# The last chunks of a gate matrix moved behind the expert rows, and all expert rows fetched whole

## The chip, the cores and the metric

The kernel runs on all 8 cores of one Trainium2 chip. Every core runs the same program on its own 32 of 256 tokens and shares nothing with the others but the memory that they read. The time is that of the slowest core, in microseconds (us) on the device, as a median of runs.

## The reference, cut to what matters

One encoder block: conditioning (adaLN), a Fourier mixer and a dilated attention, an output projection, and then a channel mixer that picks, for each token, 16 experts per head by product keys. The part around the change is the end of it:

```python
mod = (cond @ w_ada[i] + b_ada[i])[:, None, :]
shift1, scale1, gate1, shift2, scale2, gate2 = jnp.split(mod, 6, axis=-1)
...
h = _normalize(x) * (1.0 + scale2) + shift2
ffn = _peer(h, w_peer_q[i], peer_subkeys[i], peer_u[i], peer_v[i])
x = _layer_norm(DEEPNORM_ALPHA * x + (1.0 + gate2) * ffn, ln2_gain[i], ln2_bias[i])
...
ug = jnp.take(peer_u, ic, axis=0, mode='clip').astype(jnp.float32)
act = jax.nn.gelu(jnp.einsum('ced,cd->ce', ug, tc.astype(jnp.float32)), approximate=False)
vg = jnp.take(peer_v, ic, axis=0, mode='clip').astype(jnp.float32)
return jnp.einsum('ce,ced->cd', gc * act, vg)
```

`gate2` is one product of the conditioning vector with a 1024 x 1024 piece of `w_ada` (4 MB), and is needed only in the last line before the last layer norm. `ic` holds 8 heads x 16 = 128 expert ids per token; each names a row of 1024 floats in `peer_u` and one in `peer_v`.

## The kernel before, in words

A core's 32 tokens stand four times on the 128 partitions, once for each of four groups of two heads. A *column of experts* (number n of 32) is one id per partition: 128 rows of `peer_uv`, where u and v of an expert lie side by side, 8 KB together. One gather on GpSimd (L367) fetches a column: 1 MB. For each column VectorE multiplies the u half with the token's vector and sums (L752), ScalarE takes the GELU (L489), VectorE builds a selector matrix `wsel` (L755), and TensorE adds selector x v half to y in PSUM bank 2, in four products of 32 x 256 (L1054). There are 9 buffers for columns (`SLOTS`); the gather of column n waits for the products of column n - 9 (`pe_y`). From column 24 on TensorE also runs fillers whose result nobody reads (`KEEP`, L1059).

The last two columns (`LATE`) are fetched otherwise: their u halves by two gathers of 4 KB rows (L376), and then their v halves by two more (L380), by ids that VectorE doubles beforehand (`late_ids`, L734 and L735).

The ids come from a chain that starts at the end of the first layer norm: the query product (L1020), the sub-key scores (L1034), then rounds of maxima on VectorE. They are released in pieces (`IDS_AT`): column 0 first, at L723, then columns 1 to 7 (L710), and so on.

All weights come through one list on SyncE: pieces of 2 MB into 8 slots, in the order `range(16), PEERQ, PEERQ + 1, GATE2, GATE2 + 1`. So the two pieces of GATE2, each of four chunks of 128 rows, are the last thing in SyncE's queue, issued when the output projection is done (`pe_z`). TensorE multiplies them with the conditioning vector into bank 3 (`quad_product`, L920) ahead of its expert loop. At the end VectorE makes `gate2 = bank 3 + 1` and `x1 = ALPHA * x1` (L758, L759), waits for the last y, forms `hq = y * gate2` and `x1 + hq` (L763, L764), and runs the layer norm. Buffers of columns lie over slots 4 to 7; GATE2 uses slots 0 and 1, which nothing overwrites later.

Of the kernel before, what the change touches and what calls it, by code (L numbers as in the profile page):

```python
# [59 lines left out]
LATE = 2  # L60

KEEP = {**{n: (512, 512) for n in range(GATHERS - 8, GATHERS - 3)}, GATHERS - 3: (512,), GATHERS - 2: (128,),
        GATHERS - 1: (256,)}
# [4 lines left out]
def peer_encoder(nc, x, pack, rows, open_rows, in_bias, ada1, win, wmid, skt,  # L68
# [4 lines left out]
    with ExitStack() as ctx:  # L73
# [10 lines left out]
        def sem(name):  # L84
            return ctx.enter_context(nc.semaphore(name))
# [66 lines left out]
        late_ids = new("late_ids", 2 * LATE, i32)  # L152
# [71 lines left out]
        def mid3(n):  # L224
# [10 lines left out]
        in_late_v = [sem(f"in_late_v{n}") for n in range(LATE)]  # L235
# [26 lines left out]
        ids_ok, late_ok, topv_ok, gexp_ok, dot_ok, gelu_ok, wsel_ok, pe_y = (  # L262
            sem("ids_ok"), sem("late_ok"), sem("topv_ok"), sem("gexp_ok"), sem("dot_ok"), sem("gelu_ok"), sem("wsel_ok"), sem("pe_y"))
# [6 lines left out]
        def _(sp):  # L270
# [5 lines left out]
            for n in (*range(16), PEERQ, PEERQ + 1, GATE2, GATE2 + 1):  # L276
# [15 lines left out]
                elif n in WIN:  # L292
                    sp.dma_start(slot[:, 0:WEND], win[n // 2, :, 0:WEND]).then_inc(in_half[n // 2], 16)
                    sp.dma_start(slot[:, WEND:], win[n // 2, :, WEND:2 * WEND]).then_inc(in_piece[n], 16)
                elif n == PEERQ + 1:
                    sp.dma_start(slot[:, 0:2048], wmid[n - 8, :, 0:2048]).then_inc(in_half[4], 16)
                    sp.dma_start(slot[:, 2048:4096], wmid[n - 8, :, 2048:4096]).then_inc(in_piece[n], 16)
                else:
                    sp.dma_start(slot[:, 0:4096], wmid[n - 8, :, 0:4096]).then_inc(in_piece[n], 16)
# [9 lines left out]
        def _(pool):  # L309
# [51 lines left out]
            for n in range(GATHERS - LATE):  # L361
# [9 lines left out]
            half_rows = peer_uv.rearrange("e (two d) -> (e two) d", two=2)  # L371
            pool.wait_ge(late_ok, 1)
            for i in range(LATE):
                n = GATHERS - LATE + i
                pool.wait_ge(pe_y, n - SLOTS + 1)
                pool.indirect_dma_start(expert_u(n), None, half_rows,  # L376
                                        bass.IndirectOffsetOnAxis(ap=late_ids[:, i:i + 1], axis=0))\
                    .then_inc(in_expert[n % SLOTS], 16)
            for i in range(LATE):
                pool.indirect_dma_start(expert_v(GATHERS - LATE + i), None, half_rows,  # L380
                                        bass.IndirectOffsetOnAxis(ap=late_ids[:, LATE + i:LATE + i + 1], axis=0))\
                    .then_inc(in_late_v[i], 16)
# [111 lines left out]
        def _(dve):  # L494
# [238 lines left out]
            last_ids = ids[:, GATHERS - LATE:GATHERS]  # L733
            dve.tensor_scalar(late_ids[:, 0:LATE], last_ids, 2.0, None, ALU.mult)  # L734
            link(dve.tensor_scalar(late_ids[:, LATE:2 * LATE], last_ids, 2.0, 1.0, ALU.mult, ALU.add), late_ok)  # L735
# [21 lines left out]
            dve.wait_ge(pe_gate, 2)  # L757
            link(dve.tensor_scalar(gate2[:, :], bank(3, 0, QC), 1.0, None, ALU.add))  # L758
            link(dve.tensor_scalar(x1[:, :], x1[:, :], ALPHA, None, ALU.mult))  # L759
# [3 lines left out]
            link(dve.tensor_tensor(hq[:, :], bank(2, 0, QC), gate2[:, :], ALU.mult))  # L763
# [8 lines left out]
        def _(pe):  # L772
# [271 lines left out]
            quad_product(GATE2, by_cond, 3, 0, pe_gate, R_GATE2)  # L1044


            for n in range(GATHERS):
                pe.wait_ge(wsel_ok, n + 1)
                if n < GATHERS - LATE:
                    expert_in(pe, n)  # L1050
                else:
                    pe.wait_ge(in_late_v[n - GATHERS + LATE], 16)
# [4 lines left out]

                for width in KEEP.get(n, ()):
                    mm(bank(7, 0, width), ident, packed[:, 0:width], start=True, stop=True)  # L1059
# [99 lines left out]
```

## Time and profile before

| | us |
|---|---|
| median of 3 runs | 251.79 (249.81 to 252.22) |
| profiled execution, its own time | 250.79 |
| its span on the slowest core (core 6) | 248.9 |
| spans of all cores | 246.6 to 248.9 |
| TensorE busy | 165.7 (67%) |
| VectorE busy | 146.3 (59%) |
| GpSimd busy | 66.1 (27%) |
| bytes moved by DMA | 79.84 MB, mean 321 GB/s |

The span runs from the first to the last instruction of a core; the execution's own time is 1.9 us longer. The profile gives two DMA queues that matter: q1, filled by SyncE, with 46.06 MB, and q0, filled by GpSimd, with 33.56 MB. Both run on the same 16 DMA engines. "Share" is the time that packets took, as a share of these 16 engines' time. A landing is the moment at which the last engine of a transfer has reported.

### The profile page before, as it was taken

Reading aid. Unit: us, or ns where it says so; the run is one execution under the profiler, and the core shown is the slowest. Engines: PE = TensorE matmul, PEld = TensorE weight load, DVE = VectorE, ACT = ScalarE, POOL = GpSimd, SP = SyncE. Lnnn points to the kernel's source line nnn. Section 1 sums busy time; section 2 is a strip of 40 time slices with the busy share of each in tenths; the row PEclk is TensorE's granted clock in tenths of the full one; section 3 lists DMA queues with packets and bytes.
Section 4 is the critical chain, followed back from the end, with each engine's and each line's share of the span. In section 5 each row is a group of like instructions: output and inputs, shape, how many; then the busy total and the mean of one; then the engine's idle time right before and its main releaser. Section 6 shows DMA issues by size and latency. Waiting matters only on the chain.

```text
span 248.9 us, 3138 instructions; the slowest of 8 cores (246.6 to 248.9 us)
## 1 busy us (share of the span) xinstructions
PE 165.7 (67%) x1212; PEld 94.2 (38%) x1212; DVE 146.3 (59%) x339; ACT 49.4 (20%) x100; POOL 66.1 (27%) x78
## 2 busy tenths in 40 slices
PE   4936999789989398889978530365333333349963
PEld 2215987567767276457545210010000000013321
DVE  0248549789597817551621998886554364444564
ACT  2035424330513304351023000310000000000030
POOL 1587123160330700000000670254332223320000
PEclk9999999956979979799999875555555555557987
DMA  6999999999999999999999999999999999999950
GB/s 169 301 318 354 330 344 342 347 343 342 350 330 355 338 348 345 332 329 327 317 352 327 321 305 336 353 330 349 346 340 352 328 361 337 324 338 338 307 207 21
DMA packets 9120, 79.84 MB, mean 321 GB/s; under 512 B 1033, under 2 KB 1161, under 8 KB 1938
## 3 DMA queue, kind: packets, MB, share of 16 engines
q1 hardware_dynamic: 4192, 46.06, 55.1%
q0 software_dynamic: 4896, 33.56, 39.5%
q8 instruction: 9, 0.15, 0.3%
q10 hardware_dynamic: 18, 0.04, 0.1%
q14 instruction: 5, 0.04, 0.0%
HBM read 79.52 MB, written 0.13 MB: 320 GB/s over the span
## 4 chain that ended last, share of the span: by engine, by line
PE 34%; DMA 29%; DVE 23%; ACT 6%; issue 5%; POOLq 0%; POOL 0%; SPq 0%; DVEq 0%; ACTq 0%
DMA experts<-peer_uv,ids 17%; PE PS L864 11%; DMA experts<-peer_uv,late_ids 9%; PE PS L920 5%; DMA packed<-pack 3%; DVE experts L752 3%; PE PS L850 3%; DVE acc L541 2%; PE PS L1054 2%; PE PS L776 2%; PE PS L842 2%; ACT win_hi L417 2%; DVE ht L588 2%; PE PS L796 2%; PE PS L1020 1%
## 5 line engine op out<-in xcount | busy, mean ns | idle before, releaser
L1054 PE MATMUL PS<-experts,wsel 128*32 128x256 f32 x256 | 32.3, 594 | 52.4 <-DVE wsel L755 50.5
L752 DVE CUSTOM_DVE_ANT_0 experts<-experts,PS 128x1024 f32<-128x1024 f32 x32 | 39.0, 1219 | 27.5 <-DMA experts<-peer_uv,ids 27.0
L367 POOL DMA_INDIRECT experts<-peer_uv,ids x30 | 28.5, 949 | 96.5 <-DVE ids L723 51.6
L1054 PEld LDWEIGHTS PS<-experts,wsel 128*32 128x32 f32 x256 | 6.2, 135 | 79.7 <-DVE wsel L755 73.8
L355 POOL TENSOR_TENSOR win_lo<-slot,win_hi 128x1024 fp32r<-128x1024 f32 x8 | 19.6, 2447 | 42.0 <-ACT win_hi L417 41.9
L864 PE MATMUL PS<-win_hi,hT_hi 128*128 128x512 f32 x48 | 23.1, 481 | 6.4 <-DVE win_lo L547 3.8
L489 ACT ACTIVATE act_w<-dots 128x1 f32<-128x1 f32 x32 | 6.5, 203 | 77.0 <-DVE dots L752 77.0
L541 DVE SCALAR_TENSOR_TENSOR acc<-slot,csil,acc 128x512 f32<-128x512 f32 x28 | 21.1, 752 | 1.0
L864 PE MATMUL PS<-win_hi,hT_lo 128*128 128x512 f32 x48 | 21.6, 450 | 0.0
L864 PE MATMUL PS<-win_lo,hT_hi 128*128 128x512 f32 x48 | 21.5, 448 | 0.0
L920 PE MATMUL PS<-slot,csilr 128*32 128x256 f32 x256 | 18.4, 438 | 3.1 <-DMA slot<-wmid 3.1
L417 ACT ACTIVATE win_hi<-slot 128x1536 fp32r<-128x1536 f32 x8 | 11.8, 1476 | 26.2 <-DVE acc L541 26.2
L864 PEld LDWEIGHTS PS<-win_hi,hT_hi 128*128 128x128 f32 x48 | 10.7, 223 | 11.6 <-issue 9.5
L1059 PE MATMUL PS<-packed,ident 128*128 128x512 f32 (+2 forms) x26 | 14.9, 693 | 0.0
L755 DVE TENSOR_SCALAR wsel<-same,act_w,gate 128x32 f32<-128x32 f32 x32 | 9.6, 301 | 8.7 <-ACT act_w L489 8.7
L920 PEld LDWEIGHTS PS<-slot,csilr 128*32 128x32 f32 x256 | 8.7, 124 | 10.4 <-DMA slot<-wmid 3.5
L864 PEld LDWEIGHTS PS<-win_lo,hT_hi 128*128 128x128 f32 x48 | 10.9, 227 | 2.1
L864 PEld LDWEIGHTS PS<-win_hi,hT_lo 128*128 128x128 f32 x48 | 10.6, 221 | 2.7
L547 DVE TENSOR_TENSOR win_lo<-slot,win_hi 128x512 fp32r<-128x512 f32 x8 | 9.9, 1234 | 0.6 <-ACT win_hi L417 0.5
L1059 PEld LDWEIGHTS PS<-packed,ident 128*128 128x128 f32 x26 | 5.2, 229 | 7.3 <-issue 7.3
L788 PE MATMUL PS<-bias_row,ones 1*128 1x512 f32 (+1 forms) x8 | 5.5, 859 | 3.2 <-DMA bias_row<-in_bias 3.2
L776 PE MATMUL PS<-ident,hn 128*128 128x128 f32 x16 | 3.9, 428 | 5.0 <-DVE hn L519 3.2
(199 smaller groups left out, 221.2 us busy)
## 6 DMA issues: line engine op xcount, KB each, us to landing
slot<-wmid SPq DMA_DIRECT2D x11, 2048.0 KB, 18.1
slot<-win SPq DMA_DIRECT2D x8, 1280.0 KB, 33.0
slot<-ada SPq DMA_DIRECT2D x4, 2048.0 KB, 31.3
slot<-wmid SPq DMA_DIRECT2D x2, 1024.0 KB, 15.4
hn<-x SPq DMA_DIRECT2D x1, 768.0 KB, 6.9
skT<-skt SPq DMA_DIRECT2D x1, 512.0 KB, 17.5
experts<-peer_uv,ids POOLq DMA_INDIRECT x30, 21.6
packed<-pack SPq DMA_DIRECT2D x1, 308.0 KB, 7.2
```

The source lines that it names most:

```text
L355: pool.tensor_tensor(lo3[q][:, kk, c], win3[q][:, kk, c], hi3[q][:, kk, c].bitcast(f32), ALU.subtract).then_inc(wlo_pool, 1)
L367: pool.indirect_dma_start(expert(n), None, peer_uv, bass.IndirectOffsetOnAxis(ap=ids[:, n:n + 1], axis=0))\
L417: act.activation(hi3[q][:, kk, :], win3[q][:, kk, 0:2 * AW], ACT.Copy).then_inc(whi_ok, 1)
L541: link(dve.scalar_tensor_tensor(acc[:, :], w[:, k, :], csil[:, k:k + 1], acc[:, :], ALU.mult, ALU.add), acc_ok if k == KD - 1 else None)
L547: dve.tensor_tensor(lo3[q][:, kk, c], win3[q][:, kk, c], hi3[q][:, kk, c].bitcast(f32), ALU.subtract).then_inc(wlo_dve, 1)
L752: dve.tensor_tensor_reduce(out=u, in0=u, in1=PS[:, 2048:3072], scale=1.0, scalar=0.0, op0=ALU.mult, op1=ALU.add, accum_out=dots[:, n:n + 1 ...
L755: dve.tensor_scalar(wsel3[:, n, :], own, act_w[:, n:n + 1], gate[:, n:n + 1], ALU.mult, ALU.mult)\
L776: return pe.transpose(dst, src, ident)
L864: last = mm(bank(3 * t + n), h[:, k, tok], weights[:, kk, c], start=n == 2 and k == 0 and i == 0, stop=k == KD - 1 and i == 2, skip_group_ ...
L920: last = mm(quad(n, a, j), left(k), mid3(first + k // 4)[:, k % 4, QC * j:QC * j + QC], start=k == 0 and opening is None and not opened, s ...
L1054: last = mm(quad(2, 0, j), wsel3[:, n, :], expert_v(n)[:, QC * j:QC * j + QC], start=n == 0, stop=n == GATHERS - 1)
L1059: mm(bank(7, 0, width), ident, packed[:, 0:width], start=True, stop=True)
```

## The change

Three things change, and the bytes that are fetched stay the same.

1. All 32 columns are gathered whole, 8 KB per row. The four gathers of halves, their semaphores and the doubled ids go.
2. SyncE fetches of the second GATE2 piece only chunk 4 (the first of its four). Chunks 5, 6 and 7 are plain copies of 128 x 4 KB, issued by GpSimd behind the last gather. TensorE multiplies chunk 5 just ahead of the last column and chunks 6 and 7 behind it.
3. Since the gate is complete only after y, VectorE no longer forms `y * (1 + gate)`. It copies y (`tq`), adds it to `ALPHA * x1`, and then adds `bank 3 * tq`.

```diff
-LATE = 2
-
-KEEP = {**{n: (512, 512) for n in range(GATHERS - 8, GATHERS - 3)}, GATHERS - 3: (512,), GATHERS - 2: (128,),
-        GATHERS - 1: (256,)}
+LATE_GATE = 5
+
+KEEP = {**{n: (512, 512) for n in range(GATHERS - 8, GATHERS - 3)}, GATHERS - 3: (512,), GATHERS - 2: (128,)}
+KEEP_GATE = 256
...
+                elif n == GATE2 + 1:
+                    sp.dma_start(slot[:, 0:D], wmid[n - 8, :, 0:D]).then_inc(in_gate[4], 16)
...
-            for n in range(GATHERS - LATE):
+            for n in range(GATHERS):
...
-            half_rows = peer_uv.rearrange("e (two d) -> (e two) d", two=2)
-            pool.wait_ge(late_ok, 1)
-            for i in range(LATE):
-                n = GATHERS - LATE + i
-                pool.wait_ge(pe_y, n - SLOTS + 1)
-                pool.indirect_dma_start(expert_u(n), None, half_rows,
-                                        bass.IndirectOffsetOnAxis(ap=late_ids[:, i:i + 1], axis=0))\
-                    .then_inc(in_expert[n % SLOTS], 16)
-            for i in range(LATE):
-                pool.indirect_dma_start(expert_v(GATHERS - LATE + i), None, half_rows,
-                                        bass.IndirectOffsetOnAxis(ap=late_ids[:, LATE + i:LATE + i + 1], axis=0))\
-                    .then_inc(in_late_v[i], 16)
+            pool.wait_ge(pe_z, 1)
+            for k in range(LATE_GATE, KD):
+                c = slice(D * (k - 4), D * (k - 3))
+                pool.dma_start(piece[(GATE2 + 1) % 8][:, c], wmid[GATE2 + 1 - 8, :, c]).then_inc(in_gate[k], 16)
...
+
+
+            dve.wait_ge(pe_y, GATHERS)
+            link(dve.tensor_copy(tq[:, :], bank(2, 0, QC)))
+            link(dve.scalar_tensor_tensor(x1[:, :], x1[:, :], ALPHA, tq[:, :], ALU.mult, ALU.add))
             dve.wait_ge(pe_gate, 2)
-            link(dve.tensor_scalar(gate2[:, :], bank(3, 0, QC), 1.0, None, ALU.add))
-            link(dve.tensor_scalar(x1[:, :], x1[:, :], ALPHA, None, ALU.mult))
-
-
-            dve.wait_ge(pe_y, GATHERS)
-            link(dve.tensor_tensor(hq[:, :], bank(2, 0, QC), gate2[:, :], ALU.mult))
+            link(dve.tensor_tensor(hq[:, :], bank(3, 0, QC), tq[:, :], ALU.mult))
             link(dve.tensor_tensor(x1[:, :], x1[:, :], hq[:, :], ALU.add))
...
-            quad_product(GATE2, by_cond, 3, 0, pe_gate, R_GATE2)
-
+            quad_product(GATE2, by_cond, 3, 0, None, R_GATE2, chunks=range(4))
+
+            def gate_chunk(k):
+                pe.wait_ge(in_gate[k], 16)
+                for j in range(NJ):
+                    last = mm(quad(3, 0, j), by_cond(k), mid3(GATE2 + 1)[:, k % 4, QC * j:QC * j + QC], start=False,
+                              stop=k == KD - 1, skip_group_check=True)
+                return last
+
+            for k in range(4, LATE_GATE):
+                gate_chunk(k)
+
+            def keep_at_work(widths):
+
+                for width in widths:
+                    mm(bank(7, 0, width), ident, packed[:, 0:width], start=True, stop=True)
 
             for n in range(GATHERS):
+                if n == GATHERS - 1:
+                    gate_chunk(LATE_GATE)
                 pe.wait_ge(wsel_ok, n + 1)
-                if n < GATHERS - LATE:
-                    expert_in(pe, n)
-                else:
-                    pe.wait_ge(in_late_v[n - GATHERS + LATE], 16)
+                expert_in(pe, n)
                 for j in range(NJ):
                     last = mm(quad(2, 0, j), wsel3[:, n, :], expert_v(n)[:, QC * j:QC * j + QC],
                               start=n == 0, stop=n == GATHERS - 1)
                 last.then_inc(pe_y, 1)
-
-                for width in KEEP.get(n, ()):
-                    mm(bank(7, 0, width), ident, packed[:, 0:width], start=True, stop=True)
+                keep_at_work(KEEP.get(n, ()))
+            for k in range(LATE_GATE + 1, KD):
+                last = gate_chunk(k)
+            last.then_inc(pe_gate, 1)
+            keep_at_work((KEEP_GATE,))
             stats_of_quads(3)
```

How the instructions stand on TensorE at the end of the expert loop, before (L1054 is y, L1059 the filler, L995 the statistics of the last layer norm):

```order
L1054 MATMUL PS<-experts,wsel 32x256 x4
L1059 MATMUL PS<-packed,ident 128x512
L1054 MATMUL PS<-experts,wsel 32x256 x4
L1059 MATMUL PS<-packed,ident 128x128
L1054 MATMUL PS<-experts,wsel 32x256 x4
L1059 MATMUL PS<-packed,ident 128x256
L995 MATMUL PS<-stat_114,same 128x24
```

and in the changed kernel (L1058 is y, L1050 the filler, L1040 a chunk of the gate):

```order
L1058 MATMUL PS<-experts,wsel 32x256 x4
L1050 MATMUL PS<-packed,ident 128x512
L1058 MATMUL PS<-experts,wsel 32x256 x4
L1050 MATMUL PS<-packed,ident 128x128
L1040 MATMUL PS<-slot_50,csilr 32x256 x4
L1058 MATMUL PS<-experts,wsel 32x256 x4
L1040 MATMUL PS<-slot_50,csilr 32x256 x8
L1050 MATMUL PS<-packed,ident 128x256
L986 MATMUL PS<-stat_114,same 128x24
```

Four products of the gate came between the last two columns, and eight behind the last.

GpSimd's queue ends before with

```order
L355 TENSOR_TENSOR win_lo_65<-slot_52,win_hi_61 128x1024 x2
L355 TENSOR_TENSOR win_lo_66<-slot_54,win_hi_62 128x1024 x2
L355 TENSOR_TENSOR win_lo_67<-slot_56,win_hi_63 128x1024 x2
L367 DMA experts<-peer_uv,ids 128x2048 x30
L376 DMA experts<-peer_uv,late_ids 128x1024 x2
L380 DMA experts<-peer_uv,late_ids 128x1024 x2
```

and in the changed kernel with

```order
L357 TENSOR_TENSOR win_lo_65<-slot_52,win_hi_61 128x1024 x2
L357 TENSOR_TENSOR win_lo_66<-slot_54,win_hi_62 128x1024 x2
L357 TENSOR_TENSOR win_lo_67<-slot_56,win_hi_63 128x1024 x2
L369 DMA experts<-peer_uv,ids 128x2048 x32
L376 DMA slot_50<-wmid 128x1024 x3
```

Four gathers of halves have become two whole ones, and three plain copies into the GATE2 slot follow.

## Rows read from the trace of the kernel before

**Rows 1.** The page, the span in 40 slices: DMA share in tenths, GB/s.

```profile
DMA  6999999999999999999999999999999999999950
GB/s 169 301 318 354 330 344 342 347 343 342 350 330 355 338 348 345 332 329 327 317 352 327 321 305 336 353 330 349 346 340 352 328 361 337 324 338 338 307 207 21
```

**Rows 2.** The chain that ended last, core 6: start us, us, what.

```profile
185.73 24.33 DMA experts<-peer_uv,ids
```

**Rows 3.** Waits on core 6 from 150 us: total us, times, longest.

```profile
DVE experts L752 <- DMA experts<-peer_uv,ids: 27.0, 22, 2.3
```

**Rows 4.** Timeline of GpSimd, core 6: start us, us, instruction, idle before it.

```profile
137.31 1.16 POOL L367 DMA_INDIRECT experts<-peer_uv,ids  x1 [51.60 <-DVE ids L723]
139.89 0.95 POOL L367 DMA_INDIRECT experts<-peer_uv,ids  x1 [1.42 <-DVE ids L710]
...
159.61 0.93 POOL L367 DMA_INDIRECT experts<-peer_uv,ids  x1 [9.85 <-PE PS L1054]
...
219.01 0.94 POOL L380 DMA_INDIRECT experts<-peer_uv,late_ids  x1 [0.30 <-issue]
```

**Rows 5.** DMA queues, core 6, 138 to 142 us, then 139 to 140: packets, MB, share.

```profile
q0 software_dynamic: 62, 0.51, 40.6%
q1 hardware_dynamic: 55, 0.64, 40.5%
...
q1 hardware_dynamic: 17, 0.20, 46.4%
q0 software_dynamic: 1, 0.01, 8.3%
```

**Rows 6.** DMA totals: core 6 at 176:196, 233:237, 126:128 us; core 3 at 233:237.

```profile
DMA packets 949, 6.93 MB, mean 347 GB/s; under 512 B 103, under 2 KB 103, under 8 KB 103
...
DMA packets 285, 1.12 MB, mean 281 GB/s; under 512 B 33, under 2 KB 33, under 8 KB 263
...
DMA packets 138, 0.70 MB, mean 350 GB/s; under 512 B 18, under 2 KB 18, under 8 KB 111
...
DMA packets 352, 1.27 MB, mean 317 GB/s; under 512 B 42, under 2 KB 42, under 8 KB 352
```

**Rows 7.** First gather and queues in 136 to 142 us of core 0; first gather of core 4.

```profile
133.32 1.16 POOL L367 DMA_INDIRECT experts<-peer_uv,ids  x1 [45.76 <-DVE ids L723]
...
q0 software_dynamic: 152, 1.16, 54.0%
q1 hardware_dynamic: 67, 0.84, 39.0%
...
132.50 1.16 POOL L367 DMA_INDIRECT experts<-peer_uv,ids  x1 [45.75 <-DVE ids L723]
```

**Rows 8.** The end: landing after issue at L380; timeline core 6; then core 4.

```profile
DMA to landing us min/median/max: 22.5/22.5/22.5
...
239.03 1.22 DVE L752 CUSTOM_DVE_ANT_0 experts<-experts,PS 128x1024 f32<-128x1024 f32 x1 [0.31 <-DMA experts<-peer_uv,late_ids]
...
240.53 0.30 DVE L755 TENSOR_SCALAR wsel<-same,act_w,gate 128x32 f32<-128x32 f32 x1 [0.27 <-ACT act_w L489]
...
241.91 1.08 PE L1054 MATMUL PS<-experts,wsel 128*32 128x256 f32 x8
243.13 0.43 DVE L763 TENSOR_TENSOR hq<-PS,gate 128x256 f32<-128x256 f32 x1 [1.65 <-PE PS L1054]
...
239.24 1.08 PE L1054 MATMUL PS<-experts,wsel 128*32 128x256 f32 x8 [2.29 <-DMA experts<-peer_uv,late_ids]
...
240.97 1.08 PE L1054 MATMUL PS<-experts,wsel 128*32 128x256 f32 x8
```

**Rows 9.** Windows 238 to 240 us: core 6, then core 7; last columns clock, share, GB/s.

```profile
238.00:240.00 2.00, 0.51 (x2) 0.00 (x0) 1.42 (x4) 0.20 (x1) 0.00 (x0) 1.00 0.88 360
...
238.00:240.00 2.00, 1.22 (x9) 0.45 (x10) 1.60 (x5) 1.27 (x2) 0.00 (x0) 0.63 0.15 59
```

**Rows 10.** Span of core 4, mean granted clock.

```profile
core 4: 248.0 us, clock 0.803
```

More of the change, by code:

```diff
@@ L151, in peer_encoder @@
         key_id, ids, lead = new("key_id", 16), new("ids", 32, i32), new("lead", 2)
-        late_ids = new("late_ids", 2 * LATE, i32)
         gate, gsum, dots, act_w = new("gate", 32), new("gsum", 4), new("dots", 32), new("act_w", 32)
@@ L234, in peer_encoder @@
         in_expert = [sem(f"in_expert{n}") for n in range(SLOTS)]
-        in_late_v = [sem(f"in_late_v{n}") for n in range(LATE)]
+        in_gate = [sem(f"in_gate{k}") for k in range(KD)]
         stored = sem("stored")
@@ L261, in peer_encoder @@
             sem("pe_q2"), sem("q2_ok"), sem("pe_qpT"), sem("qpT_ok"), sem("pe_sub"), sem("pe_hrep"))
-        ids_ok, late_ok, topv_ok, gexp_ok, dot_ok, gelu_ok, wsel_ok, pe_y = (
-            sem("ids_ok"), sem("late_ok"), sem("topv_ok"), sem("gexp_ok"), sem("dot_ok"), sem("gelu_ok"), sem("wsel_ok"), sem("pe_y"))
+        ids_ok, topv_ok, gexp_ok, dot_ok, gelu_ok, wsel_ok, pe_y = (
+            sem("ids_ok"), sem("topv_ok"), sem("gexp_ok"), sem("dot_ok"), sem("gelu_ok"), sem("wsel_ok"), sem("pe_y"))
         final_ok = sem("final_ok")
@@ L732, in _ @@
                 experts_of(b, 8, tpos[:, 16 * b + 8:16 * b + 16], TOPK)
-            last_ids = ids[:, GATHERS - LATE:GATHERS]
-            dve.tensor_scalar(late_ids[:, 0:LATE], last_ids, 2.0, None, ALU.mult)
-            link(dve.tensor_scalar(late_ids[:, LATE:2 * LATE], last_ids, 2.0, 1.0, ALU.mult, ALU.add), late_ok)
             for b in range(2):
```

## Prediction

> **What bounds the kernel now.** I read the page's slices first. The DMA row stands at 9 from the second slice to the thirty-eighth and moves about 340 GB/s nearly all the way [rows 1]: from a few microseconds after the start until the last expert has landed, the transfers decide. The chain of waits says the same of the second half: after 150 us it consists of landings of expert rows, the longest piece of 24.33 us, and it ends in the last group of y matmuls and VectorE's layer norm [rows 2, 8]. Inside the loop VectorE does wait for landings (27.0 us in 22 waits), so its work per expert is not the limit [rows 3]. The bytes are the same in both kernels. So the time is: the bytes at their rate, plus every stretch in which DMA engines have nothing to do, plus what follows the last landing. The change touches all three, and I price them in that order.
>
> **Term 1, the hand-over from weights to experts.** Until the first expert ids are known, the only work for the DMA engines is SyncE's queue, and its last transfers are the two of GATE2. GpSimd issues the first gather at 137.31 us and the second at 139.89 on core 6, the core the profile was taken on [rows 4]. The queue rows give the hand-over: between 138 and 142 us SyncE's queue q1 held 40.5% of the engines' time and GpSimd's q0 40.6% [rows 5]. Averaged over 16 engines q1 therefore ended at 138 + 4 x 0.405 = 139.6, and q0 began at 142 - 4 x 0.406 = 140.4, which is 3.1 us after the issue of the first gather. Engines were already empty for 0.8 us: on this core the reserve was used up, and it was the gather that came late, since between 139 and 140 us q1 held only 46.4% and q0 had one packet [rows 5].
>
> The change takes three chunks of 128 x 4 KB, 1.57 MB, out of q1 ahead of this point. At the 347 GB/s of 176 to 196 us [rows 6] that is 4.5 us. q1 then ends at 135.1, the gather still begins at 140.4, and nothing else is in any queue: 5.3 us empty in place of 0.8, so **+4.5 us** on core 6, all of what was moved.
>
> The other cores issue their first gather earlier. Core 0: issue 133.32, core 4: 132.50 [rows 7]. On core 0 q1 held 39.0% of 136 to 142 and q0 54.0%: q1 ended at 138.3, q0 began at 138.8. Without the chunks q1 ends at 133.8, the gather can begin at 133.32 + 3.1 = 136.4, so 2.6 us are empty in place of 0.4: **+2.2**. Core 4 has its first gather 0.8 earlier, so its gap is shorter by as much, **+1.4** [rows 7]. The first bytes that can go to an expert come no sooner, because the chain to the ids does not touch the moved chunks. Bounds for the term: nothing (if most of the 3.1 us from issue to packets were a wait behind q1) and 4.5.
>
> What was hidden so far is the other side of this: the path of matmuls and selections to the ids had up to 4.5 us of cover from GATE2, and with the cover gone each microsecond by which a core's ids are late is paid.
>
> **Term 2, the rate of the last transfers.** The last two experts come as four gathers of 4 KB rows. Between 233 and 237 us they ran at 281 GB/s on core 6 and 317 on core 3, against 347 for 8 KB rows [rows 6]. 2.10 MB at 281 take 7.5 us, at 317 6.6, at 347 6.0. In the change 0.52 MB of this goes at the rate of 8 KB rows and 1.57 MB are again 4 KB rows, now plain ones. The only plain 4 KB rows in the trace (the sub-keys, in SyncE's queue, 126 to 128 us) went at 350 GB/s [rows 6]. If all goes at 347 the gain is 1.5 on core 6 and 0.6 on core 3; if the chunks stay at 281, it is a quarter, 0.4. I take **-0.9** on core 6 and **-0.5** on the others, the middles.
>
> The sub-keys are one transfer of 512 KB and ran at full rate among their neighbours. The Trainium skill (DMA: Bandwidth & Descriptors, rules for kernel authors) asks for at least 1 MiB per transfer, which speaks against three chunks of 512 KB; by its fixed 2.0 us for each, paid one after the other, the sum would be about 5 us more. The trace disagrees.
>
> **Term 3, after the last landing.** Now the last V half is issued at 219.01, lands 22.5 us later at 241.5, and its matmuls start at 241.91, held by the group before and the filler; they take 1.08, and VectorE starts at 243.13 [rows 8]. In the change the last landing is chunk 7, with one group of four products of the same shape behind it. The last expert lands 4.5 us earlier; its product (1.22), GELU and selector are over within 1.8 us (239.03 to 240.83 [rows 8]), then come chunk 5, y and chunk 6 at about 1.1 each, which ends just as chunk 7 lands. The new copy and the x1 sum on VectorE (0.43 each by the nearest row [rows 8]) fall before it, and behind it VectorE has the same two operations as now. So the start moves from 0.4 to about 0.1 us after the landing: **-0.3** on core 6. On core 4 the two groups are 1.73 us apart with no wait before the second [rows 8]; between 0 and 1.7 can be won, and I take **-0.6**. The id arithmetic for halves on VectorE goes too; it lies before the first column's product, when all 9 buffers are filled or under way (the tenth gather is not issued before 159.61), and gives nothing [rows 4].
>
> Edits I cost at nothing: the chunks' issue on GpSimd (the last gather now leaves about 22 us before its landing, and nobody waits for GpSimd afterwards), and the wait of TensorE for chunk 5 ahead of the last expert (chunk 5 lands 3 us before the last one; behind it only y of expert 31 is queued).
>
> **The sum.** Cores in step, largest gap: +2.2 - 0.5 - 0.6 = +1.1. Core 6: +4.5 - 0.9 - 0.3 = +3.3, less about 0.5 because a core that is late has the memory to itself at the end: in 238 to 240 us core 6 drew 360 GB/s at a share of 0.88 while core 7 drew 59 [rows 9], which is 409 at a full share, and the last 3 us at 409 in place of 347 save 0.5; so +2.8. In the profiled execution (250.79, span 248.9) this would give 248.0 + 1.1 = 249.1 for core 4 [rows 10], 251.7 for core 6, and 253.6 for the whole. That execution lies 1.0 under the median of the three runs, 251.79. How late the slowest core is in those runs the times don't show. Seven of eight cores here are in step, so I take the first sum as the likeliest for the median: 251.79 + 1.1 is 252.9; with the gap between core 0's and core 4's a little less, **252.8 us**.
>
> **The rivals.**
> - *A late core decides* (chance 0.26). One core of eight gets its ids 3 to 5 us after the rest, as core 6 did, and the lost cover shows in full. For it: core 6 is the slowest core, its first gather is 4 to 5 us behind cores 0 and 4 [rows 4, 7]. Against: a run whose cores are all in step pays only 1.1. It decides once a core's first gather is over 2.5 us later than the others'. Time: 251.79 + 2.8 = 254.6.
> - *The gap is filled and the end is shorter* (0.20). If the cores share the memory, bytes that one core does not take go to another, and the 2.2 of an in-step core shrinks to half, 1.1; with 1.5 from full rate at the end and the whole 1.7 of core 4's tail: -2.1, 249.7; with no gap left -3.2, 248.6. For it: the 360 GB/s of core 6 when alone. Against: all cores reach the gap within 2 us of each other, bar the late one, so they are empty together. The Trainium skill (DMA: Bandwidth & Descriptors, specifications) puts the limit at about 358 GB/s per core, from a stack that two cores share; by that rule a neighbour could take what is left. The trace's 340 per core agrees with it.
> - *GpSimd's plain copies don't stand behind the gathers* (0.02). Should they have a queue of their own, they interleave with the last gathers, the last expert lands last, and 1.8 for product and selector come behind it: about 254.7. The trace has no plain copy from GpSimd.
> - *Each chunk pays for itself* (0.02). If every chunk waits out the 3.1 us of the hand-over before its bytes, three take 9.3 us in place of 4.5: 252.8 + 4.8 = 257.6. Against: four gathers of 512 KB came behind each other at 281 GB/s and more, with share near full [rows 1, 6]. This is what the fixed cost on that page of the Trainium skill would do here if nothing overlapped it.
> - *The forecast*, 0.50, own range 250.6 to 254.2.
>
> **Numbers.** A measurement of this kernel tells about 1%, 2.5 us, from no change: faster is under 249.3, slower over 254.3. Faster: 0.13 of the second rival and 0.02 of the forecast's edge, 0.15. Slower: 0.20 of the first, 0.02 each of the third and fourth and 0.03 of the edge, 0.27. The rest, 0.58, is within. The range 249.4 to 255.2 leaves out the far ends of both rivals.
>
> **What would show it.** In the trace of the changed kernel DMA share should fall between about 134 and 137 us, with about 2 us of empty time on cores in step and 5 on a late one, with first gathers at unchanged times; the gathers' packets should begin 3.1 us after the first issue even with q1 empty. The last four landings should be expert 31, then chunks 5, 6, 7 some 1.5 us apart, with TensorE starting chunk 7's products 0.1 us after it lands. If the dip is absent, term 1 is wrong; if the first packets come 1.5 us after the issue, its size is; if the chunks run at 280 GB/s, term 2 shrinks to 0.4.

## The result, and the profile after

The changed kernel is slower. On the same chip its median is 253.62 us (251.44 to 257.96) against 250.44 (249.54 to 252.4) for the kernel before: a ratio of 1.0109, interval 1.0085 to 1.0132, or +2.7 us. On the 251.79 of the prediction that is 254.5; the forecast was 252.8, +1.0. The profiled execution took 255.12 us, its span 252.2 on core 4.

The page of the changed kernel, its slices in 40 steps (they answer to [rows 1]), the two queues that matter, and the chain that ended last:

```profile
DMA  6999999999999999999994799999999999999970
GB/s 167 294 321 344 339 339 344 348 337 354 345 348 340 344 351 330 317 346 311 331 351 162 220 296 329 334 356 327 330 344 355 350 344 343 337 356 330 314 313 21
...
q1 hardware_dynamic: 4192, 44.49, 52.6%
q0 software_dynamic: 5040, 35.13, 40.8%
...
219.09 26.28 DMA slot<-wmid
245.41 0.68 PE PS L1040 x8
```

The row of nines now has a hole at slices 22 and 23 (132 to 145 us of core 4): 162 and 220 GB/s. The 1.57 MB have gone from q1 to q0. The chain ends in the last chunk, and its products start 0.04 us after the landing (219.09 + 26.28 = 245.37).

The first gathers on GpSimd, for core 3, core 5 and core 4 (start us, us, instruction, idle before it and releaser):

```profile
133.37 1.22 POOL L369 DMA_INDIRECT experts<-peer_uv,ids  x1 [45.76 <-DVE ids L717]
...
132.47 1.22 POOL L369 DMA_INDIRECT experts<-peer_uv,ids  x1 [45.76 <-DVE ids L717]
...
137.50 1.22 POOL L369 DMA_INDIRECT experts<-peer_uv,ids  x1 [51.61 <-DVE ids L717]
```

They come when they came before: 132.5 to 133.5 us on seven cores (132.5 to 134.3 before), 137.5 on one (137.3 before). That one is core 4 here and was core 6 before [rows 4]; the idle time ahead of the gather, 51.61 and 51.60 us, is the same within 0.01 us. In what follows, a core whose first gather comes some 3 to 5 us after the others' is *late*, and the others are *in step*; cores 0 and 1, 2 and 3, and so on are neighbours, or a pair.

The hand-over by windows. The columns are window, length, busy time of the five engines (counts in brackets), TensorE's granted clock, DMA share, GB/s. First core 3 of the kernel before:

```profile
130.00:136.00 6.00, 4.25 (x74) 2.49 (x74) 4.77 (x27) 1.46 (x2) 2.00 (x2) 1.00 0.96 337
136.00:140.00 4.00, 0.00 (x0) 0.00 (x0) 3.73 (x15) 0.00 (x0) 2.92 (x5) 1.00 0.98 354
140.00:142.00 2.00, 0.89 (x12) 0.43 (x16) 1.83 (x11) 0.00 (x0) 1.73 (x2) 0.56 0.97 324
142.00:150.00 8.00, 2.75 (x28) 0.95 (x20) 7.35 (x37) 0.00 (x0) 2.02 (x3) 0.50 1.00 343
```

The same windows of the changed kernel: core 3 (in step), then core 4 (late), then core 5 (its neighbour):

```profile
130.00:136.00 6.00, 4.06 (x68) 2.56 (x72) 3.99 (x23) 1.71 (x3) 1.51 (x2) 1.00 0.81 249
136.00:140.00 4.00, 1.06 (x20) 0.39 (x12) 3.76 (x18) 0.00 (x0) 3.19 (x4) 1.00 0.99 309
140.00:142.00 2.00, 0.00 (x0) 0.00 (x0) 1.88 (x9) 0.00 (x0) 1.46 (x3) 0.71 0.88 193
142.00:150.00 8.00, 0.00 (x0) 0.00 (x0) 7.36 (x35) 0.00 (x0) 2.58 (x3) 0.50 1.00 314
...
136.00:140.00 4.00, 3.76 (x50) 2.09 (x48) 3.62 (x23) 0.39 (x1) 1.37 (x2) 1.00 0.06 8
140.00:142.00 2.00, 0.00 (x0) 0.00 (x0) 1.93 (x10) 0.00 (x0) 1.70 (x2) 0.98 0.69 164
142.00:150.00 8.00, 0.00 (x0) 0.00 (x0) 7.35 (x37) 0.00 (x0) 5.91 (x7) 0.50 0.99 316
...
136.00:140.00 4.00, 2.52 (x32) 0.96 (x24) 3.69 (x14) 0.00 (x0) 3.13 (x4) 0.57 1.02 401
140.00:142.00 2.00, 0.00 (x0) 0.00 (x0) 1.83 (x11) 0.00 (x0) 1.55 (x2) 0.50 0.97 385
142.00:150.00 8.00, 0.00 (x0) 0.00 (x0) 5.85 (x30) 0.00 (x0) 1.87 (x2) 0.50 0.99 341
```

Three things stand in these rows. **Core 4 stood empty**: 8 GB/s for 4 us. **Core 5 took what core 4 left**, 401 and 385 GB/s; it ends at 247.0, the earliest of all, and its last expert packet is over at 239.5 us. **Core 3 lost more than its idle time.** Add rate times length from 130 to 150 us: 6.83 MB before, 5.63 after, 1.20 MB less, which at the 340 GB/s of this kernel is 3.5 us. The share column, weighted by length, fell from 19.6 to 18.6 us: only 1.0 us of the 3.5 is emptiness. The other 2.5 us are packets that took longer while the engines were busy: 309, 193 and 314 GB/s at shares of 0.99, 0.88 and 1.00, for 354, 324 and 343 before.

The end on core 4, TensorE's groups (L1040 a chunk, L1058 y) and VectorE's first operation behind the last; then what the trace says of the chunks' copies (L376), on core 4:

```profile
242.91 0.64 PE L1040 MATMUL PS<-slot,csilr 128*32 128x256 f32 x8 [0.88 <-DMA slot<-wmid]
243.46 0.64 PE L1058 MATMUL PS<-experts,wsel 128*32 128x256 f32 x8
244.19 0.64 PE L1040 MATMUL PS<-slot,csilr 128*32 128x256 f32 x8
245.41 0.64 PE L1040 MATMUL PS<-slot,csilr 128*32 128x256 f32 x8 [0.59 <-DMA slot<-wmid]
246.19 0.42 DVE L754 TENSOR_TENSOR hq<-PS,tq 128x256 f32<-128x256 f32 x1 [1.14 <-PE PS L1040]
...
L376 POOL DMA_DIRECT2D slot<-wmid x3: 565/580/597, 218.0 to 219.1; - x3
DMA to landing us min/median/max: 24.9/25.6/26.3
```

The chunks land at 218.0 + 24.9 = 242.9 and 219.1 + 26.3 = 245.4, so 1.25 us apart. VectorE goes on 0.8 us after the last landing; before it was 1.6 (241.5 to 243.13 [rows 8]).

At the end core 4 was alone in its pair, since core 5 had finished. Its windows 240 to 242 and 242 to 244 us:

```profile
240.00:242.00 2.00, 1.03 (x10) 0.46 (x10) 1.03 (x4) 0.20 (x1) 0.00 (x0) 1.00 0.98 404
242.00:244.00 2.00, 1.12 (x17) 0.31 (x16) 1.14 (x3) 1.11 (x2) 0.00 (x0) 1.00 1.02 416
```

### The profile page after: what moved, and what is told of

Same layout as the page of the kernel before. It is cut to its first block, busy times and chain, and to the rows that moved or that the text cites. A ratio compares the mean times of both kernels' runs of the same rounds, so it can differ in the third digit from the quotient of the medians.

```text
span 252.2 us, 3136 instructions; the slowest of 8 cores (247.0 to 252.2 us)
## 1 busy us (share of the span) xinstructions
PE 163.7 (65%) x1212; PEld 93.3 (37%) x1212; DVE 146.1 (58%) x337; ACT 49.4 (20%) x100; POOL 66.2 (26%) x79
## 4 chain that ended last, share of the span: by engine, by line
PE 33%; DMA 31%; DVE 23%; ACT 6%; issue 4%; POOL 1%; SPq 0%; POOLq 0%; DVEq 0%; ACTq 0%
DMA experts<-peer_uv,ids 18%; PE PS L855 11%; DMA slot<-wmid 10%; PE PS L911 5%; DVE experts L743 3%; DMA packed<-pack 3%; PE PS L841 3%; DVE acc L535 2%; PE PS L767 2%; PE PS L833 2%; ACT win_hi L411 2%; DVE ht L582 2%; PE PS L787 1%; PE PS L1011 1%; PE PS L1058 1%
## 5 line engine op out<-in xcount | busy, mean ns | idle before, releaser
L1058 PE MATMUL PS<-experts,wsel 128*32 128x256 f32 x256 | 31.8, 586 | 58.5 <-DVE wsel L746 58.3
L369 POOL DMA_INDIRECT experts<-peer_uv,ids x32 | 30.6, 955 | 101.5 <-DVE ids L717 51.6
L1058 PEld LDWEIGHTS PS<-experts,wsel 128*32 128x32 f32 x256 | 6.2, 134 | 86.0 <-DVE wsel L746 84.5
L357 POOL TENSOR_TENSOR win_lo<-slot,win_hi 128x1024 fp32r<-128x1024 f32 x8 | 19.6, 2452 | 42.0 <-ACT win_hi L411 41.9
L911 PE MATMUL PS<-slot,csilr 128*32 128x256 f32 x224 | 15.0, 416 | 0.0
L1050 PE MATMUL PS<-packed,ident 128*128 128x512 f32 (+2 forms) x26 | 14.0, 658 | 0.0
L911 PEld LDWEIGHTS PS<-slot,csilr 128*32 128x32 f32 x224 | 7.4, 118 | 5.4 <-issue 2.0
L1050 PEld LDWEIGHTS PS<-packed,ident 128*128 128x128 f32 x26 | 4.8, 209 | 6.9 <-issue 6.9
```

The source lines that it names most:

```text
L357: pool.tensor_tensor(lo3[q][:, kk, c], win3[q][:, kk, c], hi3[q][:, kk, c].bitcast(f32), ALU.subtract).then_inc(wlo_pool, 1)
L369: pool.indirect_dma_start(expert(n), None, peer_uv, bass.IndirectOffsetOnAxis(ap=ids[:, n:n + 1], axis=0))\
L911: last = mm(quad(n, a, j), left(k), mid3(first + k // 4)[:, k % 4, QC * j:QC * j + QC], start=k == 0 and opening is None and not opened, s ...
L1058: last = mm(quad(2, 0, j), wsel3[:, n, :], expert_v(n)[:, QC * j:QC * j + QC], start=n == 0, stop=n == GATHERS - 1)
```

## The experiments

They ran on three chips. On the first (kernel before 254.59 us): whole rows alone, one chunk behind, two behind, and the cover put back. On the second (250.72): four chunks behind, the filled hole, the changed kernel once more, and halves then chunks. On the third (250.87): one half, both fillers, and rows in order. Every ratio is against the kernel before on the same chip, with its 95% interval; of the kernel before there is one trace, and tails and idle times are set beside that one. "Tail" is the time from the end of a core's last packet to the end of its span.

### How much does each part cost alone?

**Joint (whole) rows, nothing put behind.** All of GATE2 in SyncE's queue. The new end on VectorE (copy of y, sum, product, sum) stays.

```diff
-LATE_GATE = 5
+LATE_GATE = 8
...
-            pool.wait_ge(pe_z, 1)
-            for k in range(LATE_GATE, KD):
...
```

> All 32 columns in joint rows and the new end on VectorE, but all of GATE2 in SyncE's queue ahead of the experts, as before. Hand-over theory: the cover of GATE2 is whole again, so the DMA engines have no new gap at 134 to 140 us; the end is another 1.5 us behind the last landing, because the last column's product, GELU and selector (1.9 us) now follow it, less about 0.5 for full-rate rows: 250.4 + 1.0 = 251.4 us, between 250.6 and 252. Rival, that the loss lies in the joint rows or in the new end of TensorE and VectorE: it stays, 253 us or more.

Measured 1.0101 (1.0080 to 1.0123), +2.6 us: as much as the whole change, without any hole (share 0.06 to 0.23 us short per core between 130 and 146 us). The cost sits at the other end: the tail is 9.8 to 10.3 us, against 7.0 to 8.1 before. On core 4 the last expert landed, and then

```profile
244.65 1.22 DVE L739 CUSTOM_DVE_ANT_0 experts<-experts,PS 128x1024 f32<-128x1024 f32 x1 [0.91 <-DMA experts<-peer_uv,ids]
...
246.50 0.64 PE L1054 MATMUL PS<-experts,wsel 128*32 128x256 f32 x8 [1.65 <-DVE wsel L742]
...
247.21 0.42 DVE L747 COPY tq<-PS 128x256 f32<-128x256 f32 x1 [0.76 <-PE PS L1054]
...
248.12 0.42 DVE L750 TENSOR_TENSOR hq<-PS,tq 128x256 f32<-128x256 f32 x1
```

1.85 us pass before y may start. Then VectorE spends 0.91 us (247.21 to 248.12) on two operations that the kernel before does not have behind its last y: the copy and the first sum of the new end. In the changed kernel they run while the last chunks land. I had expected +1.0; the time is about that of the rival (the loss lies in joint rows or in the new end). So whole rows and the new end together cost 2.6 us, and the chunks behind the experts have to earn that back before they gain anything. Of the 2.4 us by which the mean tail is longer, 0.9 are those two operations, and the other 1.5 fall, by difference, to the whole rows; no run has whole rows with the old end for both columns.

**One chunk behind, and two.** LATE_GATE = 7 and 6; SyncE fetches the rest of the piece in one transfer.

```diff
-LATE_GATE = 5
+LATE_GATE = 7      # the second kernel: 6
...
-                    sp.dma_start(slot[:, 0:D], wmid[n - 8, :, 0:D]).then_inc(in_gate[4], 16)
+                    sp.dma_start(slot[:, 0:D * (LATE_GATE - 4)], wmid[n - 8, :, 0:D * (LATE_GATE - 4)]).then_inc(in_gate[4], 16)
```

> As the changed kernel, but only chunk 7 behind the gathers. Hand-over theory: 1.5 us of bytes are taken from the cover; cores in step had about 1.9 us to spare and lose nothing, a late core loses 1.5; the last column's chain then ends 0.4 us after the last landing: 250.4 + 0.5 to + 1.0, so 251.2 us. Rival (loss at the end, whatever the number of chunks): 253 us.

> As the changed kernel, but chunks 6 and 7 behind the gathers. Hand-over theory: 3.0 us are taken from the cover; cores in step lose 1.0, a late core 3.0; 250.4 + 1.5 to + 2.2, so 252.3 us, between one and three chunks. Rival (loss at the end): 253 us, as with three.

Measured 1.0053 (1.0029 to 1.0076) and 1.0023 (0.9994 to 1.0052). I had expected 251.2 and 252.3 us on a kernel before of 250.4, which is 1.003 and 1.008: the interval holds the first, and two chunks cost less than expected. The tail is 9.0 to 9.3 us with one chunk, 7.8 to 8.2 with two (7.2 on the late core); the idle time at the hand-over 0 to 0.5 us, but 2.16 on core 2 of the second kernel, whose first gather came at 138.06.

**Four behind.** LATE_GATE = 4, no GATE2 piece left in SyncE's queue but the first.

```diff
-LATE_GATE = 5
+LATE_GATE = 4
...
-            for n in (*range(16), PEERQ, PEERQ + 1, GATE2, GATE2 + 1):
+            for n in (*range(16), PEERQ, PEERQ + 1, GATE2):
```

> As the changed kernel with all four chunks of the second piece of GATE2 behind the gathers. Hand-over theory: another 1.5 us of cover gone on every core, and the end is no shorter, as three already hide the last column: 1.5 us above the changed kernel, ratio 1.016. Rival (loss not in the cover): as the changed kernel, 1.01 or less.

Measured 1.0168 (1.0117 to 1.0219), as expected, though the interval overlaps that of three chunks on the same chip (1.0065 to 1.0145). Idle time 1.9 to 5.2 us on cores in step and 6.8 and 7.0 on two late ones; the tail 6.9 to 7.3, hardly shorter than with three. Core 5's first window shows the hole, share 0.33:

```profile
130.00:136.00 6.00, 4.47 (x76) 2.58 (x76) 4.18 (x24) 1.67 (x2) 1.71 (x2) 1.00 0.33 127
```

With 0, 1, 2, 3 and 4 chunks behind, the ratios are 1.010, 1.005, 1.002, 1.011 and 1.017: a valley (the first three points from one chip, the others from others). Up to two, each chunk shortens the tail; beyond, it is short already (on the mean 7.2 and 7.4 us in the two profiles with three, 7.1 with four) and a further chunk mostly takes cover away. No point of it is shown to lie under 1: the kernel before has a tail of 7.6 us and the full cover.

### Is the missing cover the cause?

**The cover put back.** The changed kernel, in which SyncE fetches chunks 5 to 7 as well, so 1.57 MB are moved twice, and GpSimd's copies wait for those.

```diff
+                    sp.dma_start(slot[:, D:4 * D], wmid[n - 8, :, D:4 * D]).then_inc(in_spare, 16)
...
-            pool.wait_ge(pe_z, 1)
+            pool.wait_ge(in_spare, 16)
```

> The changed kernel, in which SyncE also fetches chunks 5 to 7 ahead of the experts as before, and GpSimd fetches them a second time behind the gathers; TensorE reads them at the end. 1.57 MB more, 4.5 us at the rate of the rest. Hand-over theory: these bytes run where the DMA engines are otherwise empty, so against the changed kernel a core in step pays 4.5 less its gap of 2 to 3, and a late core nothing: 254 to 256 us. Rival, that the engines are as busy as before at the hand-over and the loss is elsewhere: 253.6 + 4.5 = 258 us.

Measured 1.0158 (1.0134 to 1.0183). That is within the 254 to 256 us expected (250.4 x 1.0158 = 254.4). Moving 1.57 MB more costs 4.5 us by the rate, 1.8%; over the changed kernel it cost 0.5%, some 1.3 us. So 3 us of the transfers were free: that is what the hole was worth. Core 3, from 142 us: share 0.99 and 350 GB/s, neither hole nor slow packets.

```profile
142.00:150.00 8.00, 1.97 (x20) 0.59 (x12) 5.89 (x31) 0.00 (x0) 4.42 (x5) 0.50 0.99 350
```

The changed kernel did not run on this chip, so the comparison is across two chips and the 3 us are good to about 1.

**The hole filled with work that is ready.** The changed kernel, but the first three columns are gathered by token positions, known from the start, in place of the routed ids, and issued once the query product is done. The bytes are the same.

```diff
-                if n in IDS_AT:
+                if n == 0:
+                    pool.wait_ge(pe_q2, 1)
+                if n == 3:
+                    pool.wait_ge(ids_ok, 2)
+                if n >= 8 and n in IDS_AT:
...
-                                        bass.IndirectOffsetOnAxis(ap=ids[:, n:n + 1], axis=0))\
+                                        bass.IndirectOffsetOnAxis(ap=poss[:, n:n + 1] if n < 3 else ids[:, n:n + 1], axis=0))\
```

> The changed kernel, but GpSimd gathers the first three columns by token positions in place of expert ids, as soon as the query product is done (about 129.5 us on a core in step), and columns 3 to 7 wait for the ids of the first eight; so these three columns' rows are not the reference's. Same bytes. Hand-over theory: 3 MB of gathers stand ready when SyncE's queue ends, the gap and the slow packets behind it go, on late cores too; left is the shorter end, 0.4 to 0.6 us under the kernel before: ratio 0.998, between 0.995 and 1.001. Rival, that the loss lies behind the experts (plain copies, order of the last landings): 1.01 as the changed kernel.

Measured 1.0038 (1.0012 to 1.0064), against 1.0105 for the changed kernel beside it: two thirds of the loss are back; I had expected all of it. Core 1, its first gather and its windows:

```profile
130.11 1.22 POOL L373 DMA_INDIRECT experts<-peer_uv,packed  x1 [42.36 <-PE PS L1015]
...
136.00:140.00 4.00, 0.53 (x8) 0.05 (x7) 3.76 (x20) 0.00 (x0) 2.87 (x4) 1.00 1.03 330
142.00:150.00 8.00, 0.00 (x0) 0.00 (x0) 7.38 (x39) 0.00 (x0) 1.02 (x2) 0.50 0.99 338
```

Without a hole the rate from 142 to 150 us is 338 GB/s on this core, not 314; over all eight it is 302 to 354. The cores in step end at 246.7 to 249.0; what is left is the late core, 250.9 us, whose three early gathers also came 4.7 us after core 1's (134.81).

**The changed kernel once more**, beside these.

```diff
(no edit)
```

> The changed kernel once more, beside the three that follow. On another chip it was 1.0109 of the kernel before; with two chunks behind the gathers the ratio was 1.0023 and with none 1.0101. Hand-over theory: about 1.01 again, since three chunks are one more than the cover that cores in step can spare. Rival: the three chunks themselves are harmless and the 1.0109 was that chip's, then 1.002 as with two.

Measured 1.0105 (1.0065 to 1.0145). The late core is now core 1 (first gather 137.20, 5.4 us idle, span 253.4); its neighbour, core 0, ends at 248.2. Between 142 and 150 us core 0 ran at 340 GB/s and core 6 of a pair in step at 307:

```profile
142.00:150.00 8.00, 0.00 (x0) 0.00 (x0) 7.19 (x34) 0.00 (x0) 2.51 (x3) 0.50 1.01 340
...
142.00:150.00 8.00, 0.00 (x0) 0.00 (x0) 7.38 (x35) 0.15 (x2) 2.19 (x3) 0.50 1.00 307
```

### Rows in halves as well

**Halves, then chunks.** Both: the last two experts in halves, as before, and three chunks behind the expert queue.

```diff
+LATE = 2
-            for n in range(GATHERS):
+            for n in range(GATHERS - LATE):
...
+            for i in range(LATE): ...   # U halves, then V halves, as in the kernel before
```

> The changed kernel with the last two columns in halves again, as before, and chunks 5 to 7 behind them. If joint rows gave their gain of 0.4 to 1.5 us in rate, this is slower than the changed kernel by as much. If, as the two traces say (339 GB/s from 150 us to the end in both), they gave none, it equals the changed kernel within 0.2%.

Measured 1.0130 (1.0094 to 1.0165); the interval holds the 1.0105 of the changed kernel. Tail 7.1 to 7.7 us: with chunks behind them the halves have nothing left to shorten.

**One half.** The kernel before with the last expert alone in halves.

```diff
-LATE = 2
+LATE = 1
```

> The kernel before with only the last column in halves (LATE = 1), the one before it joint. The last v half then lands 1.5 us after its u half in place of 3, and the product, GELU and selector of 1.9 us end 0.4 after it: the end grows by 0.3. If rows of 4 KB cost 0.3 us of rate each column, that is paid back: ratio 1.000, between 0.998 and 1.002. If joint rows gain nothing and the chain is as long as rows-only showed (2.3 us for both columns), it is slower by 1 us: 1.004.

Measured 1.0053 (1.0023 to 1.0083), near the 1.004 of my second case. The rate from 150 us to the last packet is 333 GB/s on the mean core, 332 before: one column in whole rows brings no rate that shows. The tail is 7.5 to 8.6 us, on the mean 0.3 longer (7.9 for 7.6). The median rose by 1.3 us; where the rest of it comes from, the profile does not show.

### Why is one core late?

**Work for TensorE between the quarters of the query.** In every late core so far the granted clock is at 0.50 to 0.54 between 50 and 60 us. Idle stretches of TensorE were filled by 5 and 8 products of 192 columns, in the changed kernel and in the kernel before. They write to a bank in which sums are open, so q and with it the choice of experts are other ones than the kernel's.

```diff
+FILL = (5, 8, 0, 0)
...
+                for _ in range(FILL[q]):
+                    mm(bank(6, 320, 512), ident, packed[:, 0:192], start=True, stop=True, skip_group_check=True)
```

> The changed kernel with 5 and 8 filler products of 192 columns on TensorE, in its idle stretches after the first and the second quarter of the weights (about 51 and 67 us); their result is not read. In every trace so far a core whose granted clock is at its lower level from 50 to 60 us issues its first gather at 137 us or later in place of 133, and is the slowest. Late-core theory: with the fillers the clock stays up there, no core is late, and the changed kernel's time falls to that of its cores in step, 1.5 to 3 us lower: ratio to the kernel before 1.000 to 1.004. Rival (late cores don't set the time, or the fillers don't hold the clock): 1.010 as before, or a little more for the time of the fillers.

> The kernel before with the same fillers. A late core costs it less, since GATE2 covers its late ids: late-core theory says 0.5 to 1 us lower, ratio 0.996 to 0.998, and the difference between this and the filled changed kernel shrinks from 1.05% to 0.4 to 0.7%. Rival: 1.000.

Measured 1.0156 (1.0138 to 1.0174) and 1.0041 (1.0018 to 1.0063): both slower than without (1.0105 and 1.0109 for the changed kernel on other chips), and my theory is gone. The clock, for core 6 of the kernel before (late), core 4 of the kernel before (in step), and core 6 of the changed kernel with the filler (late, first gather at 137.81):

```profile
50.00:60.00 10.00, 8.93 (x33) 6.84 (x32) 9.07 (x12) 2.00 (x2) 3.94 (x2) 0.51 0.97 341
84.00:92.00 8.00, 5.49 (x17) 4.38 (x18) 3.76 (x6) 0.00 (x0) 1.71 (x1) 0.79 0.99 349
...
50.00:60.00 10.00, 7.55 (x46) 5.47 (x45) 9.03 (x13) 2.00 (x2) 3.34 (x2) 1.00 1.00 344
84.00:92.00 8.00, 7.58 (x40) 5.77 (x39) 4.95 (x12) 0.22 (x1) 2.46 (x1) 1.00 1.00 349
...
50.00:60.00 10.00, 9.15 (x58) 7.04 (x58) 9.03 (x13) 2.00 (x2) 3.81 (x2) 1.00 0.99 335
84.00:92.00 8.00, 5.65 (x15) 4.50 (x16) 3.60 (x6) 0.00 (x0) 1.55 (x1) 0.57 1.00 339
```

The filler did hold 50 to 60 us at full clock. The clock then fell between 84 and 92 us all the same, and the core was late all the same. So the first stretch is not what makes a core late. The later ones do part of it, as the rows of TensorE say: on core 6 of the kernel before one product of a group and then 32 products of another, and the same on core 4.

```profile
88.69 0.63 PE L864 MATMUL PS<-win_hi,hT_hi 128*128 128x512 f32 x1
100.78 3.60 PE L920 MATMUL PS<-slot,csilr 128*32 128x256 f32 x32
...
86.10 0.39 PE L864 MATMUL PS<-win_lo,hT_hi 128*128 128x512 f32 x1
97.05 1.93 PE L920 MATMUL PS<-slot,csilr 128*32 128x256 f32 x32
```

Core 6 starts the group of L864 2.1 us behind core 4 (86.52 and 84.43); it is 3.7 behind when the group ends, 5.4 behind after L920, and 4.8 at the first gather. So some 3.3 us of the lag arise while TensorE is at its lower level in 84 to 92 us (granted clock 0.79) and 100 to 106 (0.72). Where the first 2.1 come from, and why the clock falls on one core and not on the others, stays open.

**Rows in order.** The changed kernel with the first three columns by token positions, at the usual time: if the slow packets came from scattered rows, these should run at full rate.

```diff
-                                        bass.IndirectOffsetOnAxis(ap=ids[:, n:n + 1], axis=0))\
+                                        bass.IndirectOffsetOnAxis(ap=poss[:, n:n + 1] if n < 3 else ids[:, n:n + 1], axis=0))\
```

> The changed kernel, in which the first three columns are gathered at their usual time, but by token positions, which name neighbouring rows of the table, in place of expert ids (so these rows are not the reference's). For the slow packets behind the gap (204 to 250 GB/s at 140 to 142 us with every engine busy): if scattered rows of few columns collide in memory, they go, and the rate there is 330 or more; if the cause is the start of all engines and cores together after a gap, they stay at 200 to 260.

A single execution took 255.73 us. The windows 140 to 142 us give 254, 315, 406, 307, 250 and 295 GB/s on the six cores that are neither late nor beside the late one, a mean of 304, against 221 in the profile of the changed kernel and 272 in its second profile. That is neither the 330 of one theory nor the 200 to 260 of the other. It decides nothing.

## Why the prediction was right and where it was wrong

**What bounds the kernel: right.** The time moved with bytes at 340 GB/s, holes and tail, and the experiments can be read in these three, but for part of the one with one half. The dip came, at unchanged first gathers, and the last landings are expert 31 and then the three chunks.

**Term 1 on a late core: right.** Predicted 5.3 us empty in place of 0.8, +4.5. On core 4 the idle time between 130 and 146 us is 5.25 us, against 0.53 on core 6 before: +4.7.

**Term 1 on cores in step: the holes were smaller than forecast, their price larger.** Averaged over the engines as in the prediction, q0 began 3.0 to 3.1 us after the issue on cores 0 and 4, but 2.1 to 2.4 us on the other six (core 5: issue 132.47, q0 at 134.5): with q1 near its end or empty the 3.1 us are an upper value. Core 0 has the hole that I worked out for it (2.65 us idle, predicted 2.6), the other cores in step 0.7 to 1.5. But behind a hole the packets are slow at a full share, which the sum did not have: 2.5 of the 3.5 us on core 3. The last packet comes 2.5 us later on the mean of the six cores that are neither late nor beside the late one (242.4 for 239.9). I had priced a hole by its width; what follows it costs as much again.

**Term 2: not borne out.** From 150 to 235 us the mean core has 338 GB/s before and 339 after, up to its last packet 332 and 334 (the 339 in the expectation of halves then chunks is the rate up to about 235 us). Over 30 MB the 2 GB/s are 0.5 us, but they can't be put down to whole rows: with halves and chunks together the rate is 334 as well. I took the 281 of the half rows on core 6 [rows 6] for their rate; the changed kernel's core 4 has 303 in the same place, with whole rows, and over all cores this window has 300 to 311 after, 277 to 317 before:

```profile
233.00:237.00 4.00, 3.86 (x16) 1.18 (x14) 2.23 (x4) 0.20 (x1) 0.00 (x0) 1.00 1.01 303
237.00:241.00 4.00, 1.83 (x15) 0.49 (x15) 2.05 (x6) 0.41 (x2) 0.00 (x0) 1.00 0.94 362
```

So the low rate goes with that stretch of time and not with the kind of row. The experiment with one half says the same. The chunks themselves, 512 KB each, landed 1.25 us apart, so each did not pay for itself.

**Term 3: right in size.** The mean tail went from 7.6 to 7.3 us on cores in step (7.4 in the second profile of the changed kernel), and by 0.5 on the late core (7.7 to 7.2); predicted -0.6 and -0.3. On the late core most of it is the clock: its last group took 0.64 us at a granted clock of 1.00, and 1.08 at 0.50 before. What I had not asked is what pays for it: whole rows and the new end alone lengthen the tail by 2.4 us, and the chunks win that back.

**The choice of the core: the step that failed most.** "Seven of eight cores here are in step, so I take the first sum as the likeliest for the median." The time is that of the slowest core, and a first gather at 136.8 us or later is on one core in eight of the fourteen profiles and on two in four, never a fixed one. Of the other two, the one with the early gathers has its late core 4 to 5 us behind the others instead, and the kernel before with the filler has three cores at 135.6 to 136.3. A late core among the eight is the rule, not the exception. With cover it costs little (1.3 us over the median core before), without it 2.6. The sum for the late core was +2.8; the spans of the slowest cores went from 248.9 to 252.2, +3.3; the ratio of the two kernels gives +2.7. The rival "a late core decides" (254.6) is what happened. That its number is met to 0.1 us by the 254.5 measured is partly luck: its sum has -0.9 for a rate of whole rows that no run shows, and only -0.5 for the end alone, where core 4 drew 381, 404 and 416 GB/s in the three windows from 238 to 244 us; against 340 that is worth 1.1 us. The measured time lies inside the range 249.4 to 255.2, but outside the forecast's own 250.6 to 254.2: what holds the range is the chance given to this rival. The forecast (252.8) had the direction and too little of it, since cores in step, which it counted on, are 2.2 us slower themselves (247.4 to 249.6 on the mean), not 1.1.

**The rival of the filled gap: its mechanism is there, where a core is late.** Core 5 drew 401 GB/s while core 4 drew 8. By the Trainium skill (DMA: Bandwidth & Descriptors, section Bandwidth) two streaming cores of one memory domain each get about half of it, some 358 GB/s, and the higher figures hold when the other is idle. The trace agrees: 340 with both at work, 401 and 385 with one idle. At the hand-over it helps the wrong core, the neighbour, which was not the slowest. But core 5 finished early by it, and so core 4 had the memory to itself at the end (404 and 416 GB/s): a part of its hole came back, not the whole.

**What stays open:** why the packets are slow for some 10 us after a hole when both cores of a pair restart (300 to 320 GB/s between 142 and 150 us on all twelve such cores of the two profiles of the changed kernel, 326 to 343 on the seven cores in step of the kernel before, 315 on its late one), and why on one core the clock falls and the ids come 4 to 5 us late.

None of the versions beats the kernel before; two chunks behind comes nearest (1.0023, interval on both sides of 1).

## What to carry to other kernels

A transfer that is needed late is not free to move late: ask what it covers where it stands, and on which core the cover is thinnest, since the slowest of eight cores sets the time and one or two of eight were late in 12 of 14 executions profiled. When work is moved behind the last landing to shorten the tail, move only as much as the tail needs (here two chunks of eight) and look at the row of DMA share at the place it came from. And when one edit has several parts, price each alone: here whole rows and the new end cost 2.6 us (1.0101), and with three chunks behind the experts the loss was still as large (1.0109), since what the tail won the hand-over lost.

## What the runs showed of the hardware that was not expected

- After a hole in the transfers of both cores of a pair, the engines were busy but slow: 193 GB/s at a share of 0.88 on core 3, then 314 at 1.00 for 8 us, against 343 at 1.00 without the hole.
- A core whose neighbour is idle ran at 401 GB/s for 4 us at a share of 1.02, and core 4 at 416 at 1.02 once its neighbour was done, where 343 at 1.00 is the rate with both at work: a full share does not tell the rate, since the time of a packet depends on the other core.
- From the issue of the first gather to packets on the engines on average took 2.1 to 2.4 us on six cores and 3.0 to 3.1 on two, with the other queue at its end or empty.
- Plain copies of 512 KB from GpSimd stood in the same queue as its gathers (q0) and behind them, landing 1.25 us apart.
- The same 32 products took 3.60 us on a late core and 1.93 on one in step (granted clock 0.72 and 1.00 in 100 to 106 us): of the 4.8 us by which the ids came late, some 3.3 arose at the lower clock.
